# One half column of products in every step of attention, and the first halves of the output left in their own banks

### Which function is being tuned?

```
z = h @ w_in[layer]
a_u, a_v, a_g, b_q, b_k, b_v, b_g = jnp.split(z, SPLIT_POINTS, axis=-1)
...
out_a = chunk_sgu(a_u, a_v, a_g, ...)          # gelu(a_u) * mixed * silu(a_g)
out_b = neighborhood_attention(q, k, v, ck, cv, rpb[layer]).reshape(B, L, D_B) * jax.nn.silu(b_g)
mix = jnp.concatenate([out_a, out_b], axis=-1) @ w_out[layer]
new_x = x + gate * mix
```

### Which lines change?

Steps 0 to 15 now hold two pieces in step 0 and one in each later step, so the 16 half columns end in step 14, step 15 has the first half of output tile 0, and the other seven follow after the steps: tile 1 before the last sum of values, tiles 2 to 7 behind it. No first half is copied out: each stays in its own bank and the second half is accumulated onto it. The low part of the last gated column (`outa(3, 1)`) moves from GpSimd, where it stood ahead of the divisions, to VectorE, in step 15. The rounding of the attention's outputs moves from steps 11, 12 and 15 to step 15 and after.

```diff
-DOUBLE, HELD = 5, 3
-OUTB_AT = (11, 12, 15)
+OUTB_AT = (NPAIR - 1, NPAIR)
-B_OUT = (3, 4, 5, 7, 6, 0, 1, 2)
+B_OUT = (7, 0, 1, 2, 3, 4, 5, 6)
-PIECES = NPAIR + DOUBLE
+PIECES = NPAIR + 1
 def pieces_until(u):
-    return max(0, min(2 * (u + 1), u + 1 + DOUBLE, PIECES))
+    return min(u + 2, PIECES) if u >= 0 else 0
 def columns_at(u, gate):
-    return [c for c in range(GROUPS) if step_of(2 * (c + GROUPS if gate else c) + 1) == u]
+    return [c for c in range(GROUPS) if 2 * (c + GROUPS if gate else c) == u]
...
-                for c in columns_at(u - 1, True):
-                    if c == GROUPS - 1:
-                        split_outa(c)
...
             def first_half_of_out(n):
-                held = n >= KT - HELD
-                if held:
+                if B_OUT[n] == B_X:
+                    pe.wait_ge(ga_silued, GROUPS)
+                elif B_OUT[n] < B_PT:
                     pe.wait_ge(added, ITEMS)
-                elif n:
-                    pe.wait_ge(half_taken, n)
+                elif B_OUT[n] < B_O:
+                    pe.wait_ge(p_copied_a, ITEMS)
+                    pe.wait_ge(p_copied_d, ITEMS)
                 else:
-                    pe.wait_ge(ga_silued, GROUPS)
+                    pe.wait_ge(outb_made, NG)
...
-                    pe.wait_ge(outa_split, k + 1)
+                    if k < GROUPS - 1:
+                        pe.wait_ge(outa_split, k + 1)
+                    else:
+                        pe.wait_ge(last_outa_split, 1)
...
-                last = column_products(banks[:, B_OUT[n]], w_slot(NIN + KT + n), 1, not held, True)
+                last = column_products(banks[:, B_OUT[n]], w_slot(NIN + KT + n), 1, False, True)
...
-            first_half_of_out(KT - 3)
+            first_half_of_out(1)
             sum_values(NPAIR - 1)
-            first_half_of_out(KT - 2)
-            first_half_of_out(KT - 1)
+            for n in range(2, KT):
+                first_half_of_out(n)
...
# VectorE
+                for c in columns_at(u - 1, True):
+                    if c == GROUPS - 1:
+                        dve.wait_ge(outa_rounded, c + 1)
+                        nc.vector.tensor_tensor(outa(c, 1), branch[c], outa(c, 0).bitcast(F32), ALU.subtract
+                                                ).then_inc(last_outa_split, 1)
...
             for n in range(KT):
-                if n < KT - HELD:
-                    add_half(n)
-                    dve.wait_ge(half_added, n + 1)
...
-                                               in1=first_half[:, n] if n < KT - HELD else x_res[:, n], op0=ALU.mult,
-                                               op1=ALU.add).then_inc(result_ready, 1)
+                                               in1=x_res[:, n], op0=ALU.mult, op1=ALU.add).then_inc(result_ready, 1)
```

More of the change, by code:

```diff
@@ L110, in pieces_until @@
 def pieces_until(u):
-    return max(0, min(2 * (u + 1), u + 1 + DOUBLE, PIECES))
-def step_of(p):
-    return p // 2 if p < 2 * DOUBLE else p - DOUBLE
+    return min(u + 2, PIECES) if u >= 0 else 0
 def columns_at(u, gate):
-    return [c for c in range(GROUPS) if step_of(2 * (c + GROUPS if gate else c) + 1) == u]
+    return [c for c in range(GROUPS) if 2 * (c + GROUPS if gate else c) == u]
 def width(t):
@@ L297, in build_program @@
         sem(n) for n in ("recip_made", "p_divided", "outb_made", "outb_rounded", "outb_split"))
-    half_out, half_taken, half_added = sem("half_out"), sem("half_taken"), sem("half_added")
-    product, result_ready = sem("product"), sem("result_ready")
+    last_outa_split = sem("last_outa_split")
+    half_out, product, result_ready = sem("half_out"), sem("product"), sem("result_ready")
     def w_slot(n):
@@ L956, in first_half_of_out @@
             def first_half_of_out(n):
-                held = n >= KT - HELD
-                if held:
+                if B_OUT[n] == B_X:
+                    pe.wait_ge(ga_silued, GROUPS)
+                elif B_OUT[n] < B_PT:
                     pe.wait_ge(added, ITEMS)
-                elif n:
-                    pe.wait_ge(half_taken, n)
+                elif B_OUT[n] < B_O:
+                    pe.wait_ge(p_copied_a, ITEMS)
+                    pe.wait_ge(p_copied_d, ITEMS)
                 else:
-                    pe.wait_ge(ga_silued, GROUPS)
+                    pe.wait_ge(outb_made, NG)
                 pe.wait_ge(*split_count(NIN + n))
-                bank, w = banks[:, B_OUT[n] if held else B_X], w_slot(NIN + n)
+                w = w_slot(NIN + n)
                 for k in range(HALF):
-                    pe.wait_ge(outa_split, k + 1)
+                    if k < GROUPS - 1:
+                        pe.wait_ge(outa_split, k + 1)
+                    else:
+                        pe.wait_ge(last_outa_split, 1)
                     at = slice(k * P, (k + 1) * P)
-                    last = three_products(bank, (w[:, 0, at], w[:, 1, at]), (outa(k, 0), outa(k, 1)), k == 0,
-                                          k == HALF - 1 and not held)
+                    last = three_products(banks[:, B_OUT[n]], (w[:, 0, at], w[:, 1, at]), (outa(k, 0), outa(k, 1)),
+                                          k == 0, False)
                 last.then_inc(half_out, 1)
             def second_half_of_out(n):
-                held = n >= KT - HELD
-                if B_OUT[n] == B_X:
-                    pe.wait_ge(half_taken, KT - HELD)
                 pe.wait_ge(*split_count(NIN + KT + n))
-                last = column_products(banks[:, B_OUT[n]], w_slot(NIN + KT + n), 1, not held, True)
+                last = column_products(banks[:, B_OUT[n]], w_slot(NIN + KT + n), 1, False, True)
                 last.then_inc(product, 1)
@@ L1003, in _ @@
             turn_probs(ITEMS - 1)
-            first_half_of_out(KT - 3)
+            first_half_of_out(1)
             sum_values(NPAIR - 1)
-            first_half_of_out(KT - 2)
-            first_half_of_out(KT - 1)
-            pe.wait_ge(p_copied_a, ITEMS)
-            pe.wait_ge(p_copied_d, ITEMS)
+            for n in range(2, KT):
+                first_half_of_out(n)
             pe.wait_ge(outb_split, NG)
@@ L1235, in round_outa @@
                 nc.scalar.activation(outa(c, 0), branch[c], ACT.Copy).then_inc(outa_rounded, 1)
-            def take_half(n):
-                act.wait_ge(half_out, n + 1)
-                nc.scalar.activation(first_half[:, n], banks[:, B_X], ACT.Copy).then_inc(half_taken, 1)
             def round_outputs(g):
@@ L1252, in _ @@
                     tanh_gate(c)
-                n = u - 1 - step_of(2 * KT)
-                if 0 <= n < KT - HELD:
-                    take_half(n)
                 if u:
@@ L1270, in _ @@
             for n in range(NPIECE + PIECES + WRING, NIN + KT + HALF):
-                if n == NPIECE + PIECES + WRING + 1:
-                    round_outputs(NG - 1)
                 round_w(n)
+                if n < NPIECE + PIECES + WRING + 2:
+                    round_outputs(n - NPIECE - PIECES - WRING + 2)
             for n in range(NIN + KT + HALF, NW):
@@ L1651, in _ @@
                     invert(2 * u + 1)
-            late = NPIECE + PIECES + WRING
-            split_w(late)
             gate_values(NG - 1)
-            split_outputs(NG - 1)
-            split_w(late + 1)
-            split_w(late + 2)
+            for n in range(NPIECE + PIECES + WRING, NIN + KT + HALF):
+                split_w(n)
+                if n < NPIECE + PIECES + WRING + 2:
+                    split_outputs(n - NPIECE - PIECES - WRING + 2)
             dve.wait_ge(xres_in, 16 * KT // 2)
             dve.wait_ge(gate_summed, 1)
[L1662 to L1666, removed]
             for n in range(KT):
-                if n < KT - HELD:
-                    add_half(n)
-                    dve.wait_ge(half_added, n + 1)
                 dve.wait_ge(product, n + 1)
```

### What does the profiler show before the change?

The page is one execution under the profiler, slowest core; times in us unless marked ns, Lnnn a source line. Parts: engine busy times, 40 slices in busy tenths (PEclk is TensorE's granted clock), DMA queues, the critical chain, the costliest instruction groups (busy, mean ns, idle before and its releaser), DMA issues.

```text
span 361.0 us, 6357 instructions; the slowest of 8 cores (359.6 to 361.0 us)
## 1 busy us (share of the span) xinstructions
PE 355.0 (98%) x2326; PEld 289.2 (80%) x2326; DVE 210.6 (58%) x502; ACT 177.9 (49%) x367; POOL 134.1 (37%) x128
## 2 busy tenths in 40 slices
PE   7999999999999999999999999999999999999996
PEld 7886677888888788888888888887787787877884
DVE  1465565586756745368947666333675785753652
ACT  3343234664564424434443667877557577663210
POOL 2100000334201211008148945777599797630000
PEclk9999999999999999999999999999999999999999
DMA  7999875153432271967665444565576655356232
GB/s 194 307 345 277 271 219 199 59 181 87 112 118 69 73 193 31 240 207 228 160 222 128 164 120 110 146 163 145 145 191 144 187 148 145 103 141 211 87 116 87
DMA packets 25551, 58.40 MB, mean 162 GB/s; under 512 B 2978, under 2 KB 7586, under 8 KB 24498
## 3 DMA queue, kind: packets, MB, share of 16 engines
q1 hardware_dynamic: 25522, 58.01, 55.8%
HBM read 53.94 MB, written 4.06 MB: 161 GB/s over the span
## 4 chain that ended last, share of the span: by engine, by line
PE 97%; POOL 1%; issue 0%; DVE 0%; ACT 0%; POOLq 0%
PE banks L362 25%; PE banks L364 23%; PE banks L363 23%; PE banks L909 5%; PE banks L872 5%; PE banks L689 5%; PE banks L892 3%; PE banks L711 2%; PE banks L670 2%; PE banks L853 1%; PE banks L658 1%; PE banks L659 1%; PE banks L724 1%; POOL w_a L614 0%; POOL x_rstd L569 0%
## 5 line engine op out<-in xcount | busy, mean ns | idle before, releaser
L1282 DVE TENSOR_TENSOR w_a<-w_raw,w_a 128x512 fp32r<-128x512 f32 x46 | 34.5, 763 | 38.7 <-ACT w_a L1022 38.6
L1022 ACT ACTIVATE w_a<-w_raw 128x512 fp32r<-128x512 f32 x64 | 38.4, 626 | 32.8 <-DMA w_raw<-weights 18.9
L362 PE MATMUL banks<-act_hi,w_a 128*128 128x512 f32 x128 | 51.5, 402 | 0.0
L364 PE MATMUL banks<-act_hi,w_a 128*128 128x512 f32 x128 | 49.9, 390 | 0.0
L363 PE MATMUL banks<-act_lo,w_a 128*128 128x512 f32 x128 | 49.9, 390 | 0.0
L566 POOL TENSOR_TENSOR h_rstd<-h_meansq,minus_half 128x8 f32<-128x8 f32 x14 | 23.9, 1709 | 52.3 <-DVE h_meansq L1328 52.3
L621 POOL TENSOR_SCALAR scores<-scores,rden 128x616 f32<-128x616 f32 (+1 forms) x32 | 27.9, 875 | 30.6 <-DVE rden L1606 30.6
L362 PE MATMUL banks<-w_a,act_hi 128*128 128x512 f32 x96 | 38.4, 400 | 0.0
L1573 DVE CUSTOM_DVE_ANT_0 scores<-banks,bias 128x616 f32<-128x616 f32 (+1 forms) x32 | 27.3, 857 | 19.0 <-PE banks L872 19.0
L363 PE MATMUL banks<-w_a,act_hi 128*128 128x512 f32 x96 | 37.4, 390 | 0.0
L364 PE MATMUL banks<-w_a,act_lo 128*128 128x512 f32 x96 | 37.4, 390 | 0.0
(11 more groups left out here) (143 smaller groups left out, 755.8 us busy)
## 6 DMA issues: line engine op xcount, KB each, us to landing
w_raw<-weights SPq DMA_DIRECT2D x72, 256.0 KB, 4.8
mod_blocks<-w_mod SPq DMA_DIRECT2D x8, 1024.0 KB, 9.7
w_gate<-w_gate SPq DMA_DIRECT2D x8, 512.0 KB, 6.5
bias<-rpb_rows SPq DMA_DIRECT2D x16, 240.0 KB, 3.6
v_win<-v_rows SPq DMA_DIRECT2D x14, 240.0 KB, 5.0
bias<-rpb_rows SPq DMA_DIRECT2D x16, 180.0 KB, 3.3
x_t<-x_rows SPq DMA_DIRECT2D x5, 512.0 KB, 5.4
x_cols<-x_columns SPq DMA_DIRECT2D x5, 512.0 KB, 4.7
```

The costliest lines, as they stand in the source:

```text
L362: nc.tensor.matmul(bank, left[0], right[0], start=first, stop=False)
L364: return nc.tensor.matmul(bank, left[1], right[0], start=False, stop=last)
L1022: nc.scalar.activation(w_slot(n)[:, 0, :], raw[n % RAW][:], ACT.Copy).then_inc(w_hi, 1)
L1282: nc.vector.tensor_tensor(w[:, 1, :], raw[n % RAW][:], w[:, 0, :].bitcast(F32), ALU.subtract).then_inc(w_split, 1)
```

### How fast was the old version?

| | before |
|---|---|
| time, median of 3 runs | 362.97 us (362.75 to 363.17) |
| the profiled execution's own time | 362.74 us |
| its span, slowest core | 361.0 us (cores 359.6 to 361.0) |
| PE busy | 355.0 us, 98% |
| PEld, DVE, ACT, POOL busy | 80%, 58%, 49%, 37% |
| granted TensorE clock | 0.998 to 1.000 |
| chain that ended last | PE 97%, POOL 1% |

### What happened to the run time?

Change in run time: +0.15%.

| | before | changed |
|---|---|---|
| time, median | 362.96 us (22 executions) | 363.53 us (22) |
| ratio | | 1.0015, 95% interval 1.0009 to 1.0021 |
| span of the slowest core in the profile | 361.0 us | 361.4 us |
| PE busy | 355.0 us | 354.8 us |
| DVE, ACT, POOL busy | 210.6, 177.9, 134.1 us | 208.2, 175.2, 129.3 us |

The account below looks back on a forecast made before the run. The prediction took TensorE to bound the kernel where the change acts. It added about 0.5 us, for late last transposes in step 15, to 362.97 us, giving 363.5 us, range 362.7 to 364.1 us.

Parts of the forecast that it names:

- TensorE bounds it, and what is taken off the other engines is off the path: Attention and output product: no matmul added or removed; five ScalarE copies and five VectorE additions go, which TensorE never awaited.
- Step 15: the last reciprocal about 0.9 us late, the last transposes 0.5 us late: Last attention step: VectorE's whole last-column gate delays the reciprocal 0.9 us; 0.44 us in hand leaves transposes 0.5 us late.
- the mean of 1.03 us that the sum used: Step 15, VectorE: product with the mixed values, 1.03 us, ahead of the second item's bias; ScalarE had 0.1 to 0.2 us in hand.
- The low part of the gated column, which the prediction had wait about as long: Step 15, VectorE: low part, about 0.69 us, needed by the first half's last three matmuls; its wait hides in the transposes' delay.
- At most the 0.2 us of the old wait is to be had: Attention and output product: TensorE waited once, 0.2 us, for GpSimd's low part of a gated column; the most the change could gain.
- Steps 1 to 4: later steps with one piece ran without a wait, I expect none there: Steps 1 to 4 lose a piece that hid bias, exponential and division; no wait expected, as later one-piece steps had none.

### Why the time came out as predicted, and which steps of it failed

The forecast was 363.5 us and the measured time is 363.53 us, against 362.96 us before. That the number fits is luck: the sum reached it by a loss of 0.5 us at the end of attention that a gain of the same change cancels, while two losses that it left out make the measured time. Attention's 16 steps are numbered from 0.

**What makes the kernel slower.** Two things. The larger, about 0.3 to 0.5 us of the slowest core's span: bias rows that come late in the fourth step of attention (step 3). Since the change that step comes earlier and steps are shorter, 6.0 us where they were 8.7 us, while the same transfers take as long or longer. GpSimd works in program order, waits up to 2.6 us for rows that only the next step needs, and makes this step's divisions late; TensorE then starts its transposes of step 4 late by 0.1 to 0.8 us. In each of the three traces with the value transfers in their old place it hits one to three cores of eight, and the time is that of the slowest: in a second set of executions its span rose by 0.49 us, the mean of the cores by 0.11 us. In the first set, where the times differ by 0.5 us on the mean, about 0.3 us are left beside the 0.20 us below. With the values' transfers moved out of the way the kernel took 362.91 us beside 362.71 us of the kernel before, the slowest span was that of the kernel before and TensorE had the wait on no core; with them put ahead of the bias rows it took 367.50 us, in part by a lower clock of TensorE after 1.7 to 3.3 us of idle time. The smaller: 0.20 us that stand outside all spans in every execution, 2.00 us against 1.80 us. They appear when a single low part of weights is moved from GpSimd to VectorE in the kernel before, and not with an idle semaphore or one more instruction on VectorE. Why they do is open.

**"TensorE bounds it, and what is taken off the other engines is off the path": held.** From the first scores to the last matmul 146.0 us before and after on seven of eight cores, though VectorE, ScalarE and GpSimd lost 2.4 to 4.8 us of work.

**"Step 15: the last reciprocal about 0.9 us late, the last transposes 0.5 us late": held in place, a little too large.** The stretch from the last scores to the last matmul grew by 0.43 us beyond the pieces moved into it. With the last reciprocal put ahead of two low parts, 0.35 us of it came back, and the kernel took 362.70 us beside 362.71 us of the kernel before. Counted from the last scores, on one core, the last reciprocal came 0.80 us later than before and the transposes 0.40 us. The product ahead of the second item's bias took 0.68 us there and not the mean of 1.03 us that the sum used, which also held slower ones elsewhere; the delay is still near 0.9 us as the low part of weights ahead of the reciprocal took 0.86 us where it had taken 0.69 us, which the sum did not have. The low part of the gated column, which the prediction had wait about as long, caused no wait.

**"At most the 0.2 us of the old wait is to be had", and nothing of it in the sum: failed.** The old wait for the low part of the gated column cost every core 0.43 us of step 11, and the change gave that back. The 0.2 us was the idle time before one matmul in the trace's list of waits. The step lengths show the whole of it: 6.70 us there, 6.27 us in the steps before it. With this low part alone on VectorE step 11 took 6.27 us and the spans fell by 0.45 us on the mean. So step 15's loss and step 11's gain cancel.

**"Steps 1 to 4: later steps with one piece ran without a wait, I expect none there": failed.** In two traces of the changed kernel step 4 took 6.54 us on one core and 6.37 to 7.08 us on three, and 6.28 to 6.30 us on the others. The later steps do not prove the early ones. The early steps also carry the values of the second group, and bias rows of the wider second table, 240 KB in place of 180 KB an item, begin to be fetched in step 2. I compared the engines' work in a step and left out the time that a transfer has from its issue to its use: on one core 6.6 us before and 4.7 us after, where landings took up to 6.7 us.

The Trainium skill, "DMA: Bandwidth & Descriptors", section "Issuing engines are not separate DMA queues", says that transfers of all issuing engines end up on the same 16 DMA engines and interleave there; here SyncE issues them all. By that rule taking the value transfers of steps 1 and 2 away frees the bias rows, and the trace agrees: the bias rows of the same stretch landed in a median of 3.4 to 4.4 us on the eight cores once the values were moved, against 4.3 to 5.9 us in the changed kernel (3.8 to 6.0 us over all three traces with the values in their old place).

### What carries over to other kernels?

When a loop is evened out so that its steps get shorter, check every transfer by the time from its issue to its first use, not only the engines' work in the step; a producer that runs in program order passes a late transfer on to whatever stands behind it, even where that doesn't need it. Price a wait by the length of the step against its neighbours', not by the idle time in a list of waits, and count the gains of a change with the same care as its losses. On several cores the time is the slowest core's, so look at the slowest and the mean of many executions: a loss that hit one to three cores of eight here moved the mean of the spans by 0.11 us and the slowest by 0.49 us.

### What did the runs show of the hardware that I had not expected?

- The time holds a part outside all cores' spans that depends on the program and not on the execution: 1.80 us (scatter 0.03) in the kernel before, 2.00 to 2.02 us in seven kernels that make one or three low parts more on VectorE and as many less on GpSimd.
- A wait that the list of waits puts at 0.15 to 0.17 us, and on some cores doesn't list at all, lengthened its step by 0.43 us on all eight cores. On the core shown, the matmul behind it started 0.31 us later than the pace of 0.23 us has it, and the next one 0.34 us behind it.
- The same transfers of bias rows landed after 3.5 to 6.7 us on one core and 2.7 to 5.6 us on another in one execution. GpSimd's longest wait for them ranged from 0.4 to 2.6 us over the cores of another, and why these cores differ no run here shows.
- In the run with all value transfers ahead of the bias rows, five cores whose TensorE had idled 1.7 to 3.3 us fell to a granted clock of 0.50 (1.2 GHz) in that wait or behind it, and three that had idled 1.2 to 1.6 us kept 1.00. A late transfer can so cost more than its wait: step 4 of one core grew by 5.9 us with 3.1 us of idle time.
